# Last stage of a two-block layer: row tile 0 turned within row tile 1's products, the first gate block split by row tile

**Trace summary.** How to read it: one execution, slowest core, us unless ns; L and a number is a source line. 1 busy time by engine, 2 the same in 40 slices (tenths; PEclk the granted TensorE clock), 3 DMA queues, 4 the chain that set the end, 5 groups by cost and what they waited for, 6 DMA issues and landing times. The chain is left out here.

```text
span 1719.8 us, 21771 instructions; the slowest of 8 cores (1687.9 to 1719.8 us)
## 1 busy us (share of the span) xinstructions
PE 1592.6 (93%) x8683; PEld 1344.5 (78%) x8683; DVE 1005.5 (58%) x1493; ACT 608.3 (35%) x933; POOL 315.9 (18%) x304
## 2 busy tenths in 40 slices
PE   6999999998999997999997898999999677679996
PEld 6888886676777776888886897888888667579996
DVE  6864622156978406653533656899788467544544
ACT  4642212211111116443432782342323274334442
POOL 3620010100101014111211782211111153000000
PEclk9999999999999998999999998888999899889998
DMA  6435144355554352325332532222232393555552
GB/s 196 134 96 124 44 67 114 91 157 155 176 164 157 108 191 104 111 74 147 94 115 98 171 111 76 63 87 77 74 97 62 111 312 93 123 169 184 184 184 74
DMA packets 97204, 213.66 MB, mean 124 GB/s; under 512 B 27896, under 2 KB 52488, under 8 KB 92096
## 3 DMA queue, kind: packets, MB, share of 16 engines
q1 hardware_dynamic: 82384, 169.70, 32.5%
q0 software_dynamic: 12416, 38.38, 7.7%
q10 hardware_dynamic: 2304, 4.20, 0.7%
HBM read 174.49 MB, written 37.76 MB: 123 GB/s over the span
## 5 line engine op out<-in xcount | busy, mean ns | idle before, releaser
L113 PE MATMUL fc_ps<-fc_x_hi,fc_w_hi 128*128 128x512 f32 (+1 forms) x792 | 310.2, 392 | 7.5 <-DVE fc_w_lo L126 3.8
L113 PE MATMUL fc_ps<-fc_x_lo,fc_w_hi 128*128 128x512 f32 (+1 forms) x792 | 304.3, 384 | 0.0
L113 PE MATMUL fc_ps<-fc_x_hi,fc_w_lo 128*128 128x512 f32 (+1 forms) x792 | 304.3, 384 | 0.0
L2253 DVE SCALAR_TENSOR_TENSOR mc_acc<-mc_ps,mc_taps,mc_acc 128x488 f32<-128x488 f32 (+2 forms) x324 | 216.6, 668 | 28.3 <-ACT mc_acc L2113 14.2
L113 PEld LDWEIGHTS fc_ps<-fc_x_hi,fc_w_hi 128*128 128x128 f32 x792 | 149.7, 189 | 65.8 <-issue 28.9
L113 PE MATMUL mc_ps<-m_h_hi,mc_w_hi 128*128 128x512 f32 (+1 forms) x480 | 180.0, 375 | 4.7 <-DVE mc_w_lo L126 4.7
L113 PE MATMUL mc_ps<-m_h_lo,mc_w_hi 128*128 128x512 f32 (+1 forms) x480 | 179.2, 373 | 0.0
L113 PE MATMUL mc_ps<-m_h_hi,mc_w_lo 128*128 128x512 f32 (+1 forms) x480 | 179.1, 373 | 0.0
L113 PEld LDWEIGHTS fc_ps<-fc_x_hi,fc_w_lo 128*128 128x128 f32 x792 | 149.7, 189 | 29.6
L113 PEld LDWEIGHTS fc_ps<-fc_x_lo,fc_w_hi 128*128 128x128 f32 x792 | 149.8, 189 | 27.8
L113 PEld LDWEIGHTS mc_ps<-m_h_hi,mc_w_hi 128*128 128x128 f32 x480 | 98.5, 205 | 18.7 <-DVE mc_w_lo L126 5.1
(11 more groups left out here) (402 smaller groups left out, 3286.5 us busy)
## 6 DMA issues: line engine op xcount, KB each, us to landing
m_place<-in_w_ada_dram SPq DMA_DIRECT2D x24, 1024.0 KB, 7.1
m_shared<-in_w_mix_dram SPq DMA_DIRECT2D x40, 512.0 KB
ff_wg<-in_w_gate_dram SPq DMA_DIRECT2D x22, 512.0 KB, 4.5
ff_wg<-in_w_up_dram SPq DMA_DIRECT2D x22, 512.0 KB, 5.3
ff_wd<-in_w_down_dram SPq DMA_DIRECT2D x22, 512.0 KB, 3.6
m_x_rows<-in_w_mix_dram SPq DMA_DIRECT2D x20, 512.0 KB, 4.3
s_xbc<-mc_acc POOLq DMA_DIRECT2D x40, 256.0 KB, 2.7
st_ring<-s_xbc SPq DMA_DIRECT2D x16, 640.0 KB, 20.4
```

The source lines that it names most:

```text
L113: mm = nc.tensor.matmul(to, left[x], right[y], start=(first and p == 0), stop=(last and p == 2))
L2253: last = nc.vector.scalar_tensor_tensor(out=to[:, :, lo:hi], in0=of[:, :, lo + k - half:hi + k - half], scalar=taps[:, t, k:k + 1], in1=to ...
```

**Old kernel.**

| what | us |
|---|---|
| time, median of 3 runs (1708.17 to 1851.33) | 1708.78 |
| the profiled execution's own time | 1721.53 |
| its span, slowest core (core 3) | 1719.8 |
| spans of the 8 cores | 1687.9 to 1719.8 |
| PE busy | 1592.6 (93%) |
| DVE busy | 1005.5 (58%) |
| ACT busy | 608.3 (35%) |

**Computes.**

```python
# y: 256 Fourier columns and 768 state-space columns of a row
y = rms_norm(y * jax.nn.silu(z), g_ssd)
mixed = jnp.concatenate([fourier_mix(u_f), y], axis=-1) @ w_out        # 1024 x 1024
x = x + gm_x * rms_norm(mixed, g_post_mix)
hx2 = modulate(rms_norm(x, g_pre_ffn), sf_x, cf_x)                    # h * (1 + scale) + shift
x = x + gf_x * rms_norm((jax.nn.silu(hx2 @ w_gate) * (hx2 @ w_up)) @ w_down, g_post_ffn)
```

**Modification.** In `ssd_outputs`: the Fourier columns of y are split ahead of the rest, the split of w_out's block 5 moves to the end on VectorE, and the two gain rows, the modulation columns and the x2 rows are loaded here or one stage earlier, with gm and the modulation scale made here. In the last stage: TensorE turns row tile 0 ahead of block 6 of tile 1's products; the first gate block is made in two halves of 128 columns, tile 0's ahead of tile 1's turn; weights of gate block 1 are split ahead of the norms; ScalarE and VectorE finish one tile before the other. `xc` outlives its stage to hold gm, the x2 rows, sg and hidden.

```diff
@@ the stage that carries the states: loads @@
+            for i, name in enumerate(("g_pre", "shift", "scale")):
+                sp.dma_start(own["ncol"][:, i, :], columns(own[name], KD), allow_slow_non_contiguous=True).then_inc(own["cols_in"], 16)
@@ ssd_outputs: SyncE @@
                 sp.dma_start(raw(k), w_out[k * P:(k + 1) * P, :]).then_inc(w_in[k], 16)
+                if k == 5:
+                    sp.wait_ge(made_y, 1)
+                    sp.dma_start(gain_rows(0), every_partition(g_mix)).then_inc(gains_in, 16)
+                    sp.dma_start(gain_rows(1), every_partition(gate_mix)).then_inc(gains_in, 16)
@@ ssd_outputs: ScalarE @@
-                nc.scalar.activation(y_hi[:, c, :, :], y[:, c, :, :], ACT.Copy).then_inc(y_his, 1)
+                nc.scalar.activation(y_hi[:, c, KF:, :], y[:, c, KF:, :], ACT.Copy).then_inc(y_his, 1)
             for k in range(SPLIT):
                 split(k)
+            act.wait_ge(own["y_in"], 16 * 2 * OWN_CH)
+            nc.scalar.activation(y_hi[:, :, 0:KF, :], y[:, :, 0:KF, :], ACT.Copy).then_inc(f_his, 1)
@@ ssd_outputs: VectorE @@
             take(0)
-            for k in range(3, SPLIT):
-                split(k)
+            split(3)
+            split(4)
             take(1)
-            for c in chunks:
-                scale(c)
-            for c in chunks:
-                lows(c)
+            scale(0)
...
+            nc.vector.scalar_tensor_tensor(out=ncol[:, 0, :], in0=ncol[:, 2, :], scalar=1.0, in1=ncol[:, 0, :],
+                                           op0=ALU.add, op1=ALU.mult).then_inc(ab, 1)
+            dve.wait_ge(f_his, 1)
+            minus_hi(nc, y_lo[:, :, 0:KF, :], y[:, :, 0:KF, :], y_hi[:, :, 0:KF, :]).then_inc(f_los, 1)
+            scale(1)
+            lows(0)
+            lows(1)
+            split(5)
+            dve.wait_ge(gains_in, 32)
+            nc.vector.tensor_tensor(gm, *(gain_rows(i).rearrange("p (c e) -> p c e", c=2) for i in range(2)), ALU.mult).then_inc(gains, 1)
+        @block.gpsimd
+        def _(pool):
+            for r in range(OWN_CH):
+                pool.indirect_dma_start(xn[:, r, :], None, x2,
+                                        bass.IndirectOffsetOnAxis(ap=row_index[:, r:r + 1], axis=0)).then_inc(x_in[r], 16)
@@ last stage: SyncE @@
-            sp.dma_start(gm, every_partition(g_mix)).then_inc(gains_in, 16)
-            sp.dma_start(gate_row, every_partition(gate_mix)).then_inc(gains_in, 16)
...
+            load_gates(0)
+            load_gates(1)
+            load_down(0)
+            load_down(1)
+            for f in range(NW, FT):
+                sp.wait_ge(g_los, f - NW + 1)
+                load_gates(f)
+                sp.wait_ge(d_los, f - ND + 1)
+                load_down(f)
@@ last stage: TensorE @@
+            def project_rows(f, r):
+                rs = slice(r * P, (r + 1) * P)
+                for i in range(2):
+                    for k in range(KD):
+                        mm = three_products(nc, psg[f][:, i, rs], (wg_hi[:, f, i, k, :], wg_lo[:, f, i, k, :]),
+                                            (h_hi[:, k, rs], h_lo[:, k, rs]), k == 0, k == KD - 1)
+                return mm
...
             for r in range(RT):
                 for k in range(KD):
...
+                    if r == 1 and k == TURN_AT:      # TURN_AT = 6
+                        turn(0)
                     for n in range(D // NB):
...
-            for r in range(RT):
-                pe.wait_ge(scaled, r + 1)
-                for k in range(KD):
-                    tr = nc.tensor.transpose(psd[r][:, k * P:(k + 1) * P], xn[:, r, k * P:(k + 1) * P], ident[:, :])
-                tr.then_inc(turned, 1)
+            for f in range(SPLIT_ROWS):              # SPLIT_ROWS = 1
+                pe.wait_ge(g_los, f + 1)
+                pe.wait_ge(h_los, 1)
+                project_rows(f, 0)
+            turn(1)
             def project(f):
                 b = f % 2
+                if f < SPLIT_ROWS:
+                    pe.wait_ge(h_los, RT)
+                    project_rows(f, 1).then_inc(proj, 1)
+                    return
@@ last stage: ScalarE @@
             weights_hi(0)
+            weights_hi(1)
             for r in range(RT):
                 act.wait_ge(mixed, r + 1)
                 root(2 * r, psd[r][:, :], x[:, r, :])
-                if r:
-                    shift_half(r - 1)
                 act.wait_ge(x_made, r + 1)
                 root(2 * r + 1, x[:, r, :], xn[:, r, :])
-            round_off(0)
-            shift_half(1)
-            round_off(1)
-            weights_hi(1)
+                shift_half(r)
+                round_off(r)
@@ last stage: VectorE @@
             weights_lo(0)
...
+            weights_lo(1)
             for r in range(RT):
                 invert(2 * r)
...
-                if r:
-                    place_half(r - 1)
                 invert(2 * r + 1)
                 dve.wait_ge(x_made, r + 1)
                 nc.vector.tensor_scalar(xn[:, r, :], x[:, r, :], stat[:, 2 * r + 1, 2:3], None, ALU.mult).then_inc(scaled, 1)
-            place_half(RT - 1)
-            for r in range(RT):
+                place_half(r)
                 dve.wait_ge(h_his, r + 1)
                 cols = slice(r * P, (r + 1) * P)
                 minus_hi(nc, h_lo[:, :, cols], hraw(r), h_hi[:, :, cols]).then_inc(h_los, 1)
-            weights_lo(1)
```

More of the change, by code:

```diff
@@ L2675, in output_weights_lo, with ssd_outputs @@
                                           in1=w_hi[:, k, :].bitcast(F32), op0=ALU.mult, op1=ALU.subtract)
-def ssd_outputs(nc, dec, hf, hb, own, w_hi, w_lo, y_hi, y_lo, ident, ones):
+def ssd_outputs(nc, dec, hf, hb, own, w_hi, w_lo, y_hi, y_lo, ident, ones, gm, xn, x2, row_index, g_mix, gate_mix, gains_in,
+                gains, ab, x_in):
     XR = SW // P
@@ L2694, in ssd_outputs @@
         mix_f, mix_b = m.sem("mix_f"), m.sem("mix_b")
+        f_his, f_los = m.sem("f_his"), m.sem("f_los")
         (eps_set, first_y, made_y, first_skipped, skipped, gated, squared, summed, rooted, inverted, scaled, y_his, y_los,
@@ L2708, in raw, with gain_rows @@
             return third if SLOT[k] == 2 else w[:, SLOT[k], :]
+        def gain_rows(i):
+            return cs[:, 0, KD * i:KD * i + KD, :].rearrange("p k l -> p (k l)")
         def squares(c):
@@ L2823, in lows @@
                 dve.wait_ge(y_his, c + 1)
-                minus_hi(nc, y_lo[:, c, :, :], y[:, c, :, :], y_hi[:, c, :, :]).then_inc(y_los, 1)
+                minus_hi(nc, y_lo[:, c, KF:, :], y[:, c, KF:, :], y_hi[:, c, KF:, :]).then_inc(y_los, 1)
             def mix(c, way, done):
@@ L2834, in _ @@
             take(0)
-            for k in range(3, SPLIT):
-                split(k)
+            split(3)
+            split(4)
             take(1)
-            for c in chunks:
-                scale(c)
-            for c in chunks:
-                lows(c)
+            scale(0)
+            ncol = own["ncol"]
+            dve.wait_ge(own["cols_in"], 48)
+            nc.vector.scalar_tensor_tensor(out=ncol[:, 0, :], in0=ncol[:, 2, :], scalar=1.0, in1=ncol[:, 0, :],
[13 more added lines that the diff above has]
+                                        bass.IndirectOffsetOnAxis(ap=row_index[:, r:r + 1], axis=0)).then_inc(x_in[r], 16)
 def own_waves(core):
@@ L2863, in own_order, with output_rows_and_feed_forward @@
     return np.ascontiguousarray(at.reshape(TILES, P).T), np.ascontiguousarray(side, np.float32)
-def output_rows_and_feed_forward(nc, y_hi, y_lo, w_out, w_raw, gain, w_hi, w_lo, g_mix, gate_mix, x2, row_index, g_pre, shift, scale,
-                                 w_gate, w_up,
+def output_rows_and_feed_forward(nc, y_hi, y_lo, w_raw, gain, w_hi, w_lo, gm, xc, xn, x_in, ncol, w_gate, w_up,
                                  w_down, g_post, gate, out, ident, stored):
@@ L2874, in output_rows_and_feed_forward @@
     NW, ND = 2, 2
+    TURN_AT = 6
+    SPLIT_ROWS = 1
     with Mem(nc, "ff") as m:
-        xn = m.sb("xn", P, RT, D)
         h_hi, h_lo = m.sb_r("h_hi", P, KD, OWN), m.sb_r("h_lo", P, KD, OWN)
@@ L2882, in output_rows_and_feed_forward @@
         wd_hi, wd_lo = m.sb_r("wd_hi", P, 2, D), m.sb_r("wd_lo", P, 2, D)
-        sg = m.sb("sg", P, 2, OWN)
-        hidden = m.sb("hidden", P, 2, OWN)
+        sg, hidden = (xc[:, c, 0:4, :].rearrange("p (b k) l -> p b (k l)", b=2) for c in range(2))
         a_hi, a_lo = m.sb_r("a_hi", P, 2, OWN), m.sb_r("a_lo", P, 2, OWN)
@@ L2888, in output_rows_and_feed_forward @@
         gg = w_raw
-        gm, gate_row = wd[:, 1, :], x[:, 1, :]
-        ncol = m.sb("ncol", P, 3, KD)
         stat = m.sb("stat", P, 3 * RT, 4)
@@ L2895, in output_rows_and_feed_forward @@
         psd = [m.ps(f"psd{i}", P, D) for i in range(RT)]
-        w_in = [m.sem(f"w_in{i}") for i in range(2)]
         w_his, w_los, mixed, mix_normed, x_made = (m.sem(n) for n in ("w_his", "w_los", "mixed", "mix_normed", "x_made"))
```

(73 more changed lines are left out.)

**After the run.** Run time went up by 0.52%.

| | before | after |
|---|---|---|
| time, median (all runs) | 1708.78 us (1706.6 to 1851.33) | 1717.48 us (1716.68 to 1878.23) |
| ratio to before, 95% interval | | 1.0052 [1.0034, 1.0069] |
| span of the profiled execution, slowest core | 1719.8 us | 1715.8 us |
| PE busy | 1592.6 us | 1590.0 us |

The slowest core's span of the two profiled executions says nothing about the ratio: the profiled execution of before took 1721.53 us, 12.7 over the median. What can be compared is stretches of the same work on all eight cores. This table is worked out from ScalarE's timelines (mean over the cores, lowest and highest in brackets). The first stretch runs from the table load of the stage before to that of the last stage, the second from there to the first SiLU behind gate block 0, the third from there to the core's end.

A forecast was written before the change was run, and what follows sets the result against it. The prediction took TensorE to be bound by dependences around the change, not its own work. Its terms, +1.0 stage end, -0.9 turn, -1 net for the remaining half, gave about 1 us less: 1708 us, range 1702 to 1717.

The forecast's parts named there:

- What bounds the kernel here.: Around the change, TensorE is bound by dependences, not its own work, with waits of 1.97, 4.52 and 4.04 us.
- Tile 0's turn inside tile 1's products: Last stage: the 1.09 us turn ends tile 1's rows 1.1 us later; VectorE gains about as much, scaled rows stay near 1506.
- the forecast had the chain about 1 us shorter: Tile 1's vector chain gains about 1.1 us, with tile 0's work and the first gate weights out of its way.
- Tile 0's half of the gate block fills time in which TensorE waited.: First gate block, last stage: tile 0's half fits TensorE's waiting time; 5.1 us if weight loading sets the pace, 2.6 if columns.
- The turn of tile 1, 0.9 us less at the full clock: Last stage, TensorE: turning tile 1's scaled rows, 1.98 us before, saves 0.9 if the clock has stayed up.
- What is left behind the low halves: First gate block: 48 products of 128 columns replace 48 of 256; 5.1 or 2.6 us, counted as -1 us net.
- a remark that a wait of 4 us might lower the clock: First gate block: a 4 us wait ahead of the remaining half may still lower TensorE's clock.
- The pace of a product: Gate block: 256-column products start 0.21 us apart at the lower clock, so 0.11 at full; 128-column pace set by loads or columns.
- The rival: Gate block: narrow rounded products run like plain f32, 0.22 us each at full clock, 10.6 us per half; 1716 us, no separate chance.
- The end of the stage before: Stage before the last: its end was put 1 us later, +1.0 in the sum.
- the split and the gain product behind the y lows: Stage before, VectorE: last split (1.28) and gain product (1.22) follow the y lows, 2.5 us more.
- chunk 1's work would start up to 1.3 us earlier: Stage before: chunk 1's work starts up to 1.3 us earlier, no longer behind the last split.

**Why the prediction was wrong: TensorE stayed at half its full clock under the 128-column products.**

The kernel took 1717.48 us where 1708 was forecast, 0.52% [0.34, 0.69] more than before and just above the range that ended at 1717. The main cause is the first gate block in two halves of 128 columns: a product of 128 columns took as long as one of 256, TensorE stayed at its lower clock while they ran (10.3 us at a granted clock of 0.50 on six of eight cores), and tile 1's turn stood behind tile 0's half. With the block made whole again and all else of the change kept, the kernel took 1713.15 us; with both halves kept in place but their products 256 columns wide, twice the work, it took 1711.53.

Point by point:

- **What bounds the kernel here.** That TensorE waits in this stretch for the chain of norms, turn and split was right. With the block whole it idles 6.8 and 4.0 us there on the slowest core. The wait of 1.97 us for tile 0's turn, though, was read on the slowest core of before and stood there alone (0.87 on one other core, next to none on the rest).
- **Tile 0's turn inside tile 1's products** was to cost 1.1 us and be made good. It costs 1.04, and the norm of tile 1's rows starts 0.8 us later than before (25.4 for 24.6 us into the stage, means of eight cores). It was not made good: from the start of that norm to the scaled rows there are 6.7 us before and after, where the forecast had the chain about 1 us shorter. With the whole block the first SiLU comes after 45.9 us against 45.4 before, so this turn bought nothing there. It was not run alone.
- **"Tile 0's half of the gate block fills time in which TensorE waited."** This step failed. It was sized at 5.1 us at most and took 8.2 to 9.1 on six of eight cores, because the clock fell within it; tile 1's turn then ran behind it, 3.5 us after its rows were ready on the slowest core. On the two cores where the clock stayed up it took 5.5 and did fit.
- **The turn of tile 1, 0.9 us less at the full clock**, came true on those two cores (1.09 us); on the other six it took 1.93, about the 1.97 of before.
- **What is left behind the low halves** was given as 2.6 to 5.1 us, with a remark that a wait of 4 us might lower the clock, and stood in the sum as 1 us less than the whole block, a figure that no row gave. This term failed in size and in sign: tile 1's half took 9.8 to 10.3 us on every core, where the whole block had taken 7.97 on the slowest. The clock did fall, as the remark allowed (0.52 to 0.53 over that half on the two cores that had reached the wait at 1.00), but what followed was not foreseen: with 256 columns it came back 3.1 to 5.4 us after the first product, on every core before the change and with the block whole again; with 128 it did not in 10.3 us of unbroken products. It came back only in gate block 1, which therefore took 7.2 to 8.0 us from SiLU to SiLU for 5.8 before; that term was not in the sum at all, and the waits behind it took some of it back, as the whole rest grew by 0.7.
- **The pace of a product** was right, in the slower of the two cases given: 0.11 us at the full clock and 0.21 at the lower, at 128 columns as at 256 (0.12 and 0.21). The 5.1 us of the forecast are an estimate from the 0.21 (0.213 us in the trace of before, halved, times 48), and the 2.6 are half of it; at a granted clock of 1.00 the half took 5.5 us (cores 2 and 5). So between 128 and 256 columns their number did not set the pace. That the weight loads set it was the author's estimate and is not shown: a load stands beside every product at both widths (0.19 us each at the full clock, 0.33 at the lower), but no run changed the loads. For the full clock the forecast halved the 0.21, an estimate; the trace of before shows that pace, 0.12, for 256 columns within its first gate block, where the granted clock is 1.00:

```profile
1516.40 0.28 PE L113 MATMUL ff_psg<-ff_h_lo,ff_wg_hi 128*128 128x256 f32 x1
1516.52 0.29 PE L113 MATMUL ff_psg<-ff_h_hi,ff_wg_lo 128*128 128x256 f32 x1
```

- **The rival**, that narrow products run as slowly as plain float32 ones, gave 1716 us, near the measured time, by a mechanism that did not occur: it had 0.22 us a product at the full clock, where they take 0.11. They took 0.21 where the clock was halved, so the nearness of the number is luck.
- **The end of the stage before** was put 1 us later and is 3.1 us later on the mean (29.5 for 26.4). Of the terms named, the split and the gain product behind the y lows are there as forecast (2.5 us): from the end of the y lows to the stage's end there are 3.3 us on every core for 1.0 before. That chunk 1's work would start up to 1.3 us earlier brought nothing on the mean, as the y lows ended 26.2 us into the stage for 25.5 before. With the gate block whole and the split, the gain product and the gather of the x2 rows moved back, the stage took 26.9 us, and the kernel 1708.01; with the gate block whole and these three left as changed it was 29.6 and 1713.15, with intervals that overlap. This is the second cause.

The sum of what was measured, in means of eight cores: 3.1 us in the stage before, 5.1 up to the first SiLU, 0.7 behind it, 8.9 in all. Of the 5.1, some 0.7 are the later norm, 2.0 the turn of tile 1 behind tile 0's half, and 2.5 that tile 1's half took longer than the whole block had.

Under the 256-column products of gate block 1 the granted clock rose from 0.50 to 1.00 (on the slowest core 3.5 us after the first); under 48 products of 128 columns, issued without a break just before, it stayed at 0.50 over 10.3 us.

Open: what the turn of tile 0 and each of the three moves in the stage before are worth by themselves; why the clock stays down under 128-column products and comes back under 256-column ones at the same spacing, since the runs show that it does and not why; and why it fell within tile 0's half on six cores and not on two.

**What to carry to other kernels.**

Before a matmul is cut into narrower ones to fill a wait, ask two things of the rows: does a narrower one take less time (here 128 columns cost what 256 do, 0.21 us at a granted clock of 0.50), and at which clock will it and what follows it run. Work put in front of TensorE's next critical step has to fit the wait at the lower clock, not the full one: here tile 0's half took 5.5 us at the full clock, but 8.2 to 9.1 on the six cores where the clock fell, and tile 1's turn stood behind it. And work moved out of a busy stage into the one before is only free if it does not land behind that stage's last operation: here 2.5 us of it did, and from the end of the y lows to the stage's end there were 3.3 us for 1.0 before.

**What the runs showed of the hardware.**

- Products of 128 x 128 by 128 columns in the rounded float32 type start 0.11 us apart at a granted clock of 1.00 and 0.21 at 0.50, as those of 256 columns do (0.12 and 0.21).
- TensorE was busy for 10.3 us without a break at a granted clock of 0.50 with such products on six of eight cores; at 256 columns and the same spacing the clock was back 3.1 to 5.4 us after the first product, over the eight cores each of the kernel before, the changed one (in gate block 1) and the one with the block whole.
- It also fell while they ran: on six of eight cores within tile 0's half, 1.3 to 2.3 us after its first product and after a wait of 1.25 to 1.27 us. With 256 columns behind the same wait it fell on none of the eight in the 5.8 us to the turn. With double the columns in the first gate block the kernel was 6 us faster.
